# A decoder trunk on one core: the copies that build each shifted state-space table move from SP's queue to ScalarE's queue

### What is the reference?

```python
def s5_mixer(u, ...):
    ug = u.reshape(B, S, 32 groups, 16 channels)
    # per group: 64 complex states, x[t] = abar * x[t-1] + bbar @ u[t]
    _, _, xr, xi = lax.associative_scan(combine, (ar_t, ai_t, bu_re, bu_im), axis=1)
    y = einsum(c_re, xr) - einsum(c_im, xi) + d_skip * u
    y = gelu(y)
    return y * sigmoid(y @ glu_w + glu_b)
```

### What was edited?

The step list keeps its `mtin` steps, but SP no longer acts on them. ACT issues all eight copies of a block in one go at part 2 of that block, after the same waits. Bytes, shapes and the semaphore are the same.

```diff
@@ in SP's walk through the steps
-                if kind == "mtin":
-                    _, _, j, half = step
-                    key = ("s5", l, j)
-                    if half == 0:
-                        wait_read(sp, (key, 0))
-                        wait_read(sp, (key, 1))
-                        sp.wait_ge(mt_clear, l + 1)
-                        if j >= 2:
-                            wait_read(sp, (("s5", l, j - 2), 7))
-                    for jj in range(4 * half, 4 * half + 4):
-                        sp.dma_start(mt2[j % 2][jj * GC:(jj + 1) * GC, :, jj * GC:P],
-                                     kt[0:GC, :, 0:(CH - jj) * GC]).then_inc(mt_in, 16)
@@ in ACT's walk through the steps
+                if kind == "s5" and step[3] == 2:
+                    j, key = step[2], step[:3]
+                    wait_read(act, (key, 0))
+                    wait_read(act, (key, 1))
+                    act.wait_ge(mt_clear, l + 1)
+                    if j >= 2:
+                        wait_read(act, (("s5", l, j - 2), 7))
+                    for jj in range(CH):
+                        act.dma_start(mt2[j % 2][jj * GC:(jj + 1) * GC, :, jj * GC:P],
+                                      kt[0:GC, :, 0:(CH - jj) * GC]).then_inc(mt_in, 16)
```

### Where does the old version spend its time?

One profiled execution on the slowest core, in us unless ns is written; L12 is line 12 of the kernel. 1 busy time (PEld: TensorE's weight loads), 2 busy tenths in 40 slices (PEclk: granted clock), 3 DMA queues, 4 the chain that ended last, 5 costly groups with the idle time before them and its releaser, 6 DMA issues.

```text
span 1267.3 us, 16241 instructions
## 1 busy us (share of the span) xinstructions
PE 1242.5 (98%) x6144; PEld 995.6 (79%) x6144; DVE 862.2 (68%) x1368; ACT 506.2 (40%) x838; POOL 487.2 (38%) x336
## 2 busy tenths in 40 slices
PE   8999999999999999999999999999999999999998
PEld 4787788887777778888858777888877787888887
DVE  5777876876677875967476488778667788643252
ACT  4363223753534343333243632266443334433331
POOL 0143233243553434546404432414435443345551
PEclk9999999999999999999999999999999999999999
DMA  9432121133251435467434221212332323344322
GB/s 351 174 145 84 50 59 59 50 90 110 50 153 32 117 103 206 159 251 263 151 100 161 72 67 51 67 51 61 93 112 91 86 76 93 85 157 151 100 84 67
DMA packets 63438, 142.02 MB, mean 112 GB/s; under 512 B 29440, under 2 KB 31616, under 8 KB 62592
## 3 DMA queue, kind: packets, MB, share of 16 engines
q1 hardware_dynamic: 54016, 137.84, 33.3%
q10 hardware_dynamic: 9344, 3.15, 1.1%
HBM read 128.12 MB, written 10.49 MB: 109 GB/s over the span
## 4 chain that ended last, share of the span: by engine, by line
PE 91%; DVE 3%; ACT 2%; DMA 2%; issue 1%; SPq 1%; POOL 0%; ACTq 0%; DVEq 0%
PE bank L1699 24%; PE bank L1701 24%; PE bank L1700 24%; PE bank L1888 4%; PE bank L1844 2%; PE bank L1854 1%; PE bank L1868 1%; PE bank L1942 1%; PE bank L1976 1%; PE bank L1975 1%; PE bank L1710 1%; PE bank L1957 1%; PE bank L1861 1%; PE bank L1962 1%; PE bank L1932 1%
## 5 line engine op out<-in xcount | busy, mean ns | idle before, releaser
L748 POOL TENSOR_TENSOR w_lo<-raw,w_hi 128x512 fp32r<-128x512 f32 (+1 forms) x166 | 240.8, 1451 | 758.7 <-ACT w_hi L782 758.2
L1699 PE MATMUL bank<-h_hi,w_hi 128*128 128x512 f32 x896 | 361.2, 403 | 3.8 <-ACT arena L865 1.6
L1701 PE MATMUL bank<-h_hi,w_lo 128*128 128x512 f32 x896 | 349.8, 390 | 0.0
L1700 PE MATMUL bank<-h_lo,w_hi 128*128 128x512 f32 x896 | 349.4, 390 | 0.0
L782 ACT ACTIVATE w_hi<-raw 128x1024 fp32r<-128x1024 f32 (+2 forms) x170 | 178.5, 1054 | 250.4 <-PE bank L1701 212.2
L749 POOL TENSOR_TENSOR w_lo<-raw,w_hi 128x512 fp32r<-128x512 f32 (+2 forms) x166 | 253.7, 1528 | 0.0
L1699 PEld LDWEIGHTS bank<-h_hi,w_hi 128*128 128x128 f32 x896 | 168.6, 188 | 46.5 <-issue 11.8
L1700 PEld LDWEIGHTS bank<-h_lo,w_hi 128*128 128x128 f32 x896 | 168.8, 188 | 38.0 <-issue 4.2
L1701 PEld LDWEIGHTS bank<-h_hi,w_lo 128*128 128x128 f32 x896 | 168.5, 188 | 35.8
L1699 PE MATMUL bank<-w_hi,h_hi 128*128 128x512 f32 (+1 forms) x256 | 96.7, 378 | 1.7 <-ACT arena L865 0.8
L1700 PE MATMUL bank<-w_lo,h_hi 128*128 128x512 f32 (+1 forms) x256 | 94.7, 370 | 0.0
(11 more groups left out here) (281 smaller groups left out, 1797.3 us busy)
## 6 DMA issues: line engine op xcount, KB each, us to landing
raw<-in_wfull SPq DMA_DIRECT2D x170, 512.0 KB, 3.6
arena<-in_wada SPq DMA_DIRECT2D x48, 512.0 KB, 6.2
x_scratch<-xm SPq DMA_DIRECT2D x2, 2048.0 KB, 8.6
arena<-x_scratch SPq DMA_DIRECT2D x2, 2048.0 KB, 8.7
arena<-in_x SPq DMA_DIRECT2D x4, 512.0 KB, 6.6
arena<-in_s5m SPq DMA_DIRECT2D x2, 1024.0 KB, 5.7
u_scratch<-arena ACTq DMA_DIRECT2D x4, 512.0 KB, 3.9
arena<-u_scratch SPq DMA_DIRECT2D x8, 256.0 KB, 2.8
```

Of the source, the lines that this page charges most:

```text
L748: nc.gpsimd.tensor_tensor(lo[:, :half], raw_chunk(n)[:, :half], hi[:, :half].bitcast(F32), ALU.subtract)
L1699: mm(out_, a_hi, b_hi, start=first, stop=False)
L1700: mm(out_, a_hi, b_lo, start=False, stop=False)
L1701: return mm(out_, a_lo, b_hi, start=False, stop=last)
```

### How long did it take before?

| | |
|---|---|
| median of 3 runs | 1267.67 us (1264.95 to 1271.52) |
| the profiled execution's own time | 1269.11 us |
| its span in the trace | 1267.3 us |
| PE busy | 1242.5 us, 98% of the span |
| DVE busy | 862.2 us, 68% |
| ACT busy | 506.2 us, 40% |
| GpSimd (POOL) busy | 487.2 us, 38% |
| chain that ended last | PE 91%, DVE 3%, ACT 2%, DMA 2%, issue 1%, SPq 1% |
| granted TensorE clock, mean | 0.997 of full speed |

### Did it help?

New time over old: 1.009, so slower.

The change made the kernel slower: 1279.68 us median (1278.23 to 1280.48) against 1267.97 us (1264.95 to 1271.52), four executions of each. The ratio is 1.009, with a 95% interval from 1.0071 to 1.0108. The profiled executions took 1278.23 us (span 1276.4 us) and 1269.11 us (span 1267.3 us), so the two traces differ by 9.1 us where the medians differ by 11.7 us. After happened to be profiled in its fastest run, and before in one above its median.

What follows compares the result with a forecast made beforehand. The prediction took the matmul engine (PE) as the bound: two layers times about 5.2 us, or 10.4 us, less about half a microsecond of relief, gave 1267.7 + 9.9 = about 1277.5 us, with 8 chances in 10 between 1270 and 1283.

Steps and rivals of the forecast that it cites:

- PE sets the time, so only its waits count: Whole kernel: the matmul engine is busy 98% of the span, and whatever makes it wait is paid at the end.
- Table 0 (that of block 0) exposes the batch, in both layers: Block 0, both layers: eight issues before the sine move sine, DVE and PE's swap matmul by about one batch.
- About 5.2 us per layer: Block 0's issue batch on ScalarE: delay of about 5.2 us in each of two layers, 10.4 us together.
- The copies of blocks 1 to 3 are absorbed: Tables 1 to 3: ScalarE sits idle for microseconds or its next product isn't needed at once, so no cost.
- Half a microsecond of relief from SP's shorter queue: Outside block 0's chain: SP's queue loses eight issues per table; about half a microsecond less elsewhere.
- The rival, that an issue doesn't hold back the next ACTIVATE: ScalarE's queue: if eight issues in a row overlap the next ACTIVATE, time stays at 1267 us; within 0.5%: chance 0.22.
- The total: Whole kernel: 9.9 us slower, from 1267.7 to about 1277.5 us; slower by over 0.5%: chance 0.75.

### Why was the prediction right?

The main cause is one batch of eight DMA issues per layer on ACT (ScalarE), in block 0, that stands between a weight split (the ACTIVATE that rounds a chunk of weights) and the sine and cosine on the path to the swap matmul of PE (TensorE, the matmul engine). PE's wait there grew from 1.33 to 5.8 us in both layers, which is 8.8 us in total (13.2 less 4.4). The medians differ by 11.7 us. The clearest part of the rest is PE's clock, which fell behind each of these longer waits (1.57 us in layer 0). With the batch moved behind the sine the kernel took 1267.8 us, as before; with only block 0's copies on ACT it took 1278.76 us, as with the whole change (1279.68 us); with half of the batch ahead of the sine it took 1273.08 us, in between.

- *PE sets the time, so only its waits count.* Right. PE's busy time stayed (1242.5 and 1241.7 us), and its longer wait is 8.8 of the 11.7 us.

- *Table 0 (that of block 0) exposes the batch, in both layers.* This step said that the batch would delay the sine and cosine, then DVE (VectorE) and PE, because PE already waits there. Right, and read from the rows: the sine and cosine at 382.19 and 382.71 us, DVE's multiply on their end, and a swap matmul that already waited 1.33 us with no other matmul between. A wait that is there already has no slack, so what reaches it is paid in full.

- *About 5.2 us per layer.* The length of the batch was right (5.23 and 5.16 us in the two layers, against 5.38 us on SP's queue in the trace before), its effect somewhat too large: 4.4 us per layer. The prediction set the issues behind the weight split. In the trace after, the batch begins at 380.98 us, 0.10 us after the split began, and hides 0.96 us under it. The rest is the 4.32 us that the sine waited, and 4.4 us at PE. So the sum of the two layers was 1.6 us too high (10.4 against 8.8 us).

- *The copies of blocks 1 to 3 are absorbed.* Right. Their 48 issues stand beside ACT's waits for weights (9.15 us) and for DVE (9.27 us), or, in block 3, ahead of work that PE needs later. Only block 0's copies on ACT cost as much as all four.

- *Half a microsecond of relief from SP's shorter queue.* Not seen in this kernel. The chain of before does pass through SP's issues of block 2 (0.9 us of it), towards a wait of PE for DVE of 0.6 us where layer 0's block 3 starts. After, that wait stood in both layers and was 1.4 us in all. In the kernel with the batch behind the sine, and in the one where only block 0's copies moved to ACT, it was gone, so the copies of blocks 1 to 3 on ACT don't bring it by themselves; what does stays open. PE's wait for GpSimd's low parts of the weights is 1.4 us in two places in both traces, and ACT waited 38.2 us for weight DMAs before and 38.5 us after.

- *The rival, that an issue doesn't hold back the next ACTIVATE.* It fell: the sine starts 0.04 us after the end of the batch. The row that suggested it was also misread. The prediction took the ACTIVATE that began at 375.76 us, 0.08 us after the `u_scratch` issue (a store on ACT's queue that took 0.37 us), for one that stands behind the issue. In the list of steps it stands ahead of it (cut from the kernel):

```python
... + gate("ag", 0, 0) + s5(0, 1)
steps += [("s5u", l, 1)] + tab(1, 0) + cm("ag", 1, 0) + s5(0, 2, 5) + ...
```

`s5(0, 1)` makes the ACTIVATEs of 375.76 and 376.71 us, `s5u` the issue of 375.68 us. So the issue ran ahead of ACTIVATEs that come before it in program order. That is another thing than letting pass an ACTIVATE that comes after it, and the row gave the rival no support.

- *What the sum left out: the clock behind a wait.* The prediction counted the wait alone. The start of block 0's part 2 to its second swap matmul, in layer 0, is the stretch that shows what came on top. Before, then after (timelines of PE):

```profile
380.97 1.89 PE L1957 MATMUL bank<-arena 128*128 128x64 f32 x16
384.19 1.12 PE L1962 MATMUL bank<-arena,cst 128*128 128x512 f32 x2 [1.33 <-DVE arena L1248]
396.09 1.02 PE L1967 MATMUL bank<-arena,cst 128*128 128x512 f32 x2
```

```profile
380.62 1.89 PE L1955 MATMUL bank<-arena 128*128 128x64 f32 x16
388.27 2.07 PE L1960 MATMUL bank<-arena,cst 128*128 128x512 f32 x2 [5.76 <-DVE arena L1246]
401.74 1.02 PE L1965 MATMUL bank<-arena,cst 128*128 128x512 f32 x2
```

Up to the first swap matmul the stretch grew from 3.22 to 7.65 us, by the wait. From there to the second, the same matmuls took 11.90 us before and 13.47 us after, 1.57 us more. In windows of 4 us of the kernel after, the last but two number of a row is the granted clock:

```profile
384.00:388.00 4.00, 0.00 (x0) 0.00 (x0) 0.47 (x1) 1.24 (x2) 0.49 (x1) 0.60 0.31 36
388.00:392.00 4.00, 3.73 (x8) 2.33 (x9) 2.33 (x4) 0.00 (x0) 0.00 (x0) 0.54 0.00 0
392.00:396.00 4.00, 4.00 (x19) 3.34 (x18) 3.97 (x6) 0.00 (x0) 0.00 (x0) 1.00 0.00 0
```

The granted clock fell during the 5.76 us without a matmul, PE ran its next ones mostly at the lower of its two levels (1.2 GHz, granted 0.54), and it was back at 2.4 GHz in the next window. Layer 1 of the kernel before had that loss already, behind a wait of 1.33 us (its swap matmul and two windows, then the swap matmul after):

```profile
1006.33 1.32 PE L1962 MATMUL bank<-arena,cst 128*128 128x512 f32 x2 [1.33 <-DVE arena L1248]
1004.00:1008.00 4.00, 2.67 (x13) 1.80 (x13) 1.60 (x3) 1.55 (x3) 2.50 (x2) 0.89 0.15 14
1008.00:1012.00 4.00, 4.00 (x14) 3.15 (x13) 3.83 (x6) 0.00 (x0) 0.00 (x0) 0.68 0.00 0
```

```profile
1016.62 2.08 PE L1960 MATMUL bank<-arena,cst 128*128 128x512 f32 x2 [5.70 <-DVE arena L1246]
```

So block 0 lost 6.00 us in layer 0, where the clock had not fallen before, and 4.22 us in layer 1, where it had (part 2 started 5.94 us later there than before, the first swap matmul 10.29 us later, the second 10.16 us later). The trace of before had one more such fall in layer 1's block 2, which after didn't have, 1.65 us the other way. With 0.4 us less at the start of the program and 0.9 us more in block 3 of the two layers, this makes the 9.1 us between the traces.

The medians differ by 2.6 us more, and the mean granted clock of each timed execution bears on that. Of 21 executions of the kernel before, three with 1.000 took 1265.67 to 1266.10 us and nine with 0.997 took 1267.17 to 1270.15 us; the four of the changed kernel had 0.994 down to 0.992. So falls come and go with the execution. An estimate: 1265.9 us (the mean of those three), plus what the swap matmul waits more, plus 1.6 us for each fall in the trace, gives 1269.1 us for the kernel before (two falls), 1277.9 us for the changed one (two) and 1274.2 us for the one with half the batch ahead of the sine (three); these executions took 1269.11, 1278.23 and 1273.67 us. It misses by 1.6 us for SP's eight in one go (no fall, 1264.27 us). By it the 2.9 us that the waits leave of the 11.7 us are about two falls. How many falls each timed execution had isn't known, so this share is not shown.

- *The total.* 9.9 us were forecast and 11.7 us measured. That it came so near is in part luck: the waits were set 1.6 us too high, which made up for some of what the sum took off or left out, the half microsecond of relief and the clock.

The Trainium skill, in "DMA: Bandwidth & Descriptors", section "Issuing engines are not separate DMA queues", says that issuing from several engines only saves sequencer time, which "is usually small relative to the DMA itself". For one issue this trace roughly agrees: it took 0.62 us on ACT's queue, and its copy landed in 3.0 us (medians). Eight in a row took 5.23 us, longer than one copy needs to land, and the price was not the sequencer's time but that of the sine behind it.

### What carries over to other kernels?

An engine that computes pays for its DMA issues in program order: about 0.6 us for each small strided copy here. Before moving issues to such a queue, look for the first instruction behind them on that engine, and follow it to the bottleneck engine; a wait of that engine which exists already, however short (1.33 us here), says that what reaches it of the delay will be paid in full. If the queue has to be used, put the issues behind the instruction that others wait for: the same 64 issues on ACT cost nothing measurable once block 0's eight stood behind the cosine.

### What was not expected of the hardware?

- An issue on ACT's queue starts while the ACTIVATE ahead of it still runs (380.98 us, 0.10 us into a 1.06 us split). It can even start before ACTIVATEs that precede it in program order: with the batch behind the sine and cosine, its first issue began at 382.52 us and the sine at 383.26 us, and the `u_scratch` issue began at 375.68 us, 0.08 us before the first of four ACTIVATEs that precede it. The next ACTIVATE in program order, though, waits for the batch: it began 0.04 us after eight issues (386.21, 386.25) and 0.05 us after four (383.93, 383.98).
- A wait of PE as short as 1.33 us was followed by the lower clock in layer 1 of the kernel before (granted 0.68) and not in layer 0 (granted 1.00, 384 to 396 us); with SP issuing all eight in one go it was not followed by it in layer 1 either (granted 1.00, 1000 to 1012 us). Behind the six waits of 3.1 to 5.8 us in block 0 it fell each time, in both layers of the three kernels that have them (granted 0.50 to 0.57 in the 4 us window with the lowest clock). What decides for the short ones stays open.
